# A decoder layer on eight cores: one transfer for the last column of x, an own norm turned through inverse roots, and fourteen places for raw weight chunks

## The chip, the cores and the metric

The kernel runs on the 8 cores of one Trainium2 chip, in float32 throughout. Each core computes one block of 128 tokens of the output; the cores don't talk to each other. The time is the device time of the slowest core, in microseconds (us).

## The reference, cut to what matters

Sequence 1024, model width 1024, inner width 2816, one layer:

```python
mod = silu(c) @ w_mod + b_mod; sh1, sc1, g1, sh2, sc2, g2, sh3, sc3, g3 = split(mod, 9)
h = norm(x, norm_ffn1) * (1 + sc1) + sh1
x = x + 0.5 * g1 * ((silu(h @ gate1) * (h @ up1)) @ down1)
h = norm(x, norm_mix) * (1 + sc2) + sh2
x = x + g2 * (concat(sliding_window_gqa(h), latent_attention(h)) @ w_o)
h = norm(x, norm_ffn2) * (1 + sc3) + sh3
x = x + 0.5 * g3 * ((silu(h @ gate2) * (h @ up2)) @ down2)
return norm(x, norm_final)          # norm(x, g) = x / sqrt(mean(x * x) + 1e-6) * g
```

## The kernel before

**Stages.** A core holds `x` turned (features on the partitions, 8 columns of 128 features by 1024 tokens) because its latent attention needs keys of every token. The first norm and first FFN run over all 1024 tokens, from about 30 to 720 us. Then come the second norm, the projections and attention (to about 833 us), whose queries are only the core's own 128 tokens. From there on only the own block is left: the own norm of `x2`, the second FFN and the final norm.

**Number format.** A weight chunk is 128x1024 float32 (512 KB). ScalarE rounds it to a high part (`hi2_part`, L1670 in the second FFN), VectorE subtracts to get the low part (`lo2_part`, L2240), and TensorE makes three matmuls (low x high, high x low, high x high) in the place of one exact one. In the rows these carry the names `w_hi`, `w_lo`, `h_hi`, `h_lo`, `uT_hi`, `uT_lo`.

**The second FFN** has 66 chunks in a fixed order (`STREAM2`): for each group `c` of inner columns (six groups, the first 256 wide, the others 512) the gate chunks, the up chunks, and then the down chunks of group `c - 1`; the down chunks of the last group end it. SyncE loads chunk `n` into raw place `n % 12` once chunk `n - 12` has been split (`lo2_split`); the split parts live in 6 places, freed when TensorE has used them (`w2_used`). The places lie in memory that earlier stages have left, and share their semaphores. A 512-wide chunk is 6 matmuls of 128x512, a 256-wide one 12 matmuls of 128x256. `turn_inner(c)` turns the product of group `c` by 4 transposes (L1219), `inner_hi` (ScalarE, L1719) and `inner_lo` (VectorE, L2293) split it, and `down2(c)` (L1229) uses it; the turn of the last group comes after the down chunks of the group before it.

**The own norm.** TensorE's last product of the mixer (`mix`, L1149) is summed over 8 values of `k` in two banks; VectorE adds it to the residual half by half (L2247, L2248), ScalarE squares each half, and after the sum, the square root and the reciprocal (`own_rstd`), VectorE writes `xn = x2 * own_rstd` (L2267), TensorE turns it by 8 transposes (L1193), ScalarE and VectorE scale and shift two columns each (L1692, L2271), and four columns at a time are split (L1697, L2274). The first gate matmul (L1212) waits for the first four.

**The first norm.** `x` arrives column by column; the last column comes as two halves (L622), each squared (L1401) and summed by TensorE (L772). `keep_warm` (L791) is made of matmuls whose result nobody reads: two before the sums, one after `spread(1)` (L805).

**The order** is written out by hand: one program for each engine, in the order in which it runs, with semaphore waits between them. There is no scheduler.

## Time and profile before

| | |
|---|---|
| runs | 957.86 and 958.79 us, median 958.33 us |
| profiled execution | 957.84 us; span 956.1 us on core 7, the slowest; the spans of the cores are 938.2, 941.3, 942.2, 942.5, 943.0, 939.8, 954.4, 956.1 us |
| granted TensorE clock (mean) | 0.97 to 0.975 on cores 0 to 5, 0.950 on core 6, 0.953 on core 7 |
| busy on core 7 | TensorE 96%, weight loads 78%, VectorE 73%, ScalarE 39%, GpSimd 16% |
| chain that ended last | TensorE 91%, VectorE 4%, DMA 1%, ScalarE 1% |

TensorE is busy nearly throughout, so the share of busy time says little about a change at the stages' edges: those have to be read from the chain of waits and the timeline. "Granted clock" is the share of full speed that the chip let TensorE run at.

### The profile page before, as it was taken

The page shows a single profiled execution, that of the slowest core. Times are in us where ns is not written, and L with a number is a line of the kernel's source. Part 1 is how long each engine was busy: PE and PEld are TensorE (multiplying, and loading weights), DVE is VectorE, ACT ScalarE, POOL GpSimd, SP SyncE. Part 2 cuts the span into 40 slices and gives each one's busy share as a digit, 9 for nine tenths or more (in the row PEclk, how much of TensorE's full clock was granted, in tenths as well). Part 3 has the DMA queues.
Part 4 walks back from the last instruction along what each step waited for, and adds up shares of the span by engine and source line. Part 5 has one row for each costly group of instructions (what it writes and reads, how often), then busy time and mean ns, then how long its engine had stood idle before and what let it go on. Part 6 is the DMA issues. An engine that isn't in the chain of part 4 may idle for free.

```text
span 956.1 us, 10655 instructions; the slowest of 8 cores (938.2 to 956.1 us)
## 1 busy us (share of the span) xinstructions
PE 920.4 (96%) x3950; PEld 741.3 (78%) x3950; DVE 695.5 (73%) x956; ACT 375.4 (39%) x590; POOL 156.1 (16%) x114
## 2 busy tenths in 40 slices
PE   4899999999999999999999999999999989989996
PEld 2587888888888888888888888888887765578885
DVE  4799846777676786767877758677688776378876
ACT  4433024341422414324133142331456455387773
POOL 0000065211212112112221121311236000000000
PEclk9999999999999999999999999999989999978889
DMA  8784611130332403324134142340434249159980
GB/s 256 258 250 148 132 45 45 44 110 23 122 122 88 165 34 111 132 72 152 63 102 141 28 173 67 107 155 23 136 104 150 96 156 306 67 171 341 321 289 22
DMA packets 34312, 127.32 MB, mean 133 GB/s; under 512 B 4130, under 2 KB 4306, under 8 KB 33748
## 3 DMA queue, kind: packets, MB, share of 16 engines
q1 hardware_dynamic: 33668, 123.48, 39.3%
q0 software_dynamic: 592, 3.16, 1.6%
q8 instruction: 31, 0.51, 0.2%
q14 instruction: 21, 0.17, 0.1%
HBM read 126.09 MB, written 2.11 MB: 134 GB/s over the span
## 4 chain that ended last, share of the span: by engine, by line
PE 91%; DVE 4%; DMA 1%; ACT 1%; issue 1%; SPq 1%; POOL 0%; DVEq 0%; ACTq 0%; POOLq 0%
PE ps L765 24%; PE ps L767 24%; PE ps L766 24%; PE ps L1212 7%; PE ps L1229 4%; PE ps L1149 1%; DMA x<-xT_in 1%; PE ps L772 1%; PE ps L1078 1%; PE ps L1081 1%; PE ps L805 1%; PE ps L960 1%; PE ps L1123 1%; PE ps L1107 0%; POOL acc L691 0%
## 5 line engine op out<-in xcount | busy, mean ns | idle before, releaser
L1964 DVE SCALAR_TENSOR_TENSOR x<-ps,gate_v,x 128x512 f32<-128x512 f32 x176 | 130.4, 748 | 49.0 <-PE ps L767 47.7
L1327 ACT ACTIVATE op_hi<-s_sums 128x512 fp32r<-128x512 f32 x72 | 44.6, 630 | 211.5 <-PE ps L767 94.9
L765 PE MATMUL ps<-h_lo,op_hi 128*128 128x512 f32 x288 | 114.7, 398 | 0.0
L766 PE MATMUL ps<-h_hi,op_lo 128*128 128x512 f32 x288 | 114.4, 397 | 0.0
L767 PE MATMUL ps<-h_hi,op_hi 128*128 128x512 f32 x288 | 114.3, 397 | 0.0
L765 PE MATMUL ps<-u_lo,op_hi 128*128 128x512 f32 x288 | 113.5, 394 | 0.0
L766 PE MATMUL ps<-u_hi,op_lo 128*128 128x512 f32 x288 | 113.0, 392 | 0.0
L767 PE MATMUL ps<-u_hi,op_hi 128*128 128x512 f32 x288 | 113.0, 392 | 0.0
L1826 DVE TENSOR_TENSOR op_lo<-s_sums,op_hi 128x512 fp32r<-128x512 f32 x72 | 58.5, 823 | 48.2 <-ACT op_hi L1327 48.2
L1826 DVE TENSOR_TENSOR op_lo<-w_raw,op_hi 128x512 fp32r<-128x512 f32 x90 | 73.2, 815 | 22.9 <-ACT op_hi L1327 21.7
L767 PE MATMUL ps<-t_hi,op_hi 128*128 128x512 f32 x216 | 86.2, 399 | 0.0
L766 PE MATMUL ps<-t_hi,op_lo 128*128 128x512 f32 x216 | 86.0, 398 | 0.0
L765 PE MATMUL ps<-t_lo,op_hi 128*128 128x512 f32 x216 | 85.9, 398 | 0.0
L1774 DVE CUSTOM_DVE_ANT_0 late_raw<-late_raw,c_act 128x1024 f32<-128x1024 f32 x48 | 59.5, 1241 | 23.7 <-DMA late_raw<-w_modT_in 23.7
L2240 DVE TENSOR_TENSOR w_lo<-raw_h,w_hi 128x1024 fp32r<-128x1024 f32 x51 | 61.7, 1223 | 20.6 <-ACT w_hi L1670 20.6
L1464 ACT ACTIVATE res<-ps 128x512 f32<-128x512 f32 x72 | 42.9, 595 | 67.4 <-PE ps L767 67.2
L726 POOL TENSOR_TENSOR s_sums<-w_raw 128x512 f32<-128x512 f32 x18 | 24.5, 1360 | 267.9 <-DMA w_raw<-wstream_in 249.2
L765 PEld LDWEIGHTS ps<-h_lo,op_hi 128*128 128x128 f32 x288 | 56.0, 194 | 11.5
L766 PEld LDWEIGHTS ps<-h_hi,op_lo 128*128 128x128 f32 x288 | 55.9, 194 | 11.5
L767 PEld LDWEIGHTS ps<-h_hi,op_hi 128*128 128x128 f32 x288 | 55.7, 193 | 11.6
L766 PEld LDWEIGHTS ps<-u_hi,op_lo 128*128 128x128 f32 x288 | 54.7, 190 | 11.7 <-issue 0.2
L765 PEld LDWEIGHTS ps<-u_lo,op_hi 128*128 128x128 f32 x288 | 54.7, 190 | 11.5 <-issue 0.2
(265 smaller groups left out, 1821.0 us busy)
## 6 DMA issues: line engine op xcount, KB each, us to landing
w_raw<-wstream_in SPq DMA_DIRECT2D x91, 512.0 KB, 5.4
raw_h<-wstream_in SPq DMA_DIRECT2D x51, 512.0 KB, 8.2
late_raw<-w_modT_in SPq DMA_DIRECT2D x48, 512.0 KB, 3.3
mod_raw<-w_modT_in SPq DMA_DIRECT2D x24, 512.0 KB, 5.9
x<-xT_in SPq DMA_DIRECT2D x7, 512.0 KB, 9.4
wo_hi<-wo_in SPq DMA_DIRECT2D x1, 3072.0 KB, 13.3
line_dram<-one_line_dram POOLq DMA_DIRECT2D x1, 1536.0 KB, 14.9
w_uq<-uq_in SPq DMA_DIRECT2D x1, 1024.0 KB, 7.6
```

What stands on the lines that cost most here:

```text
L726: nc.gpsimd.tensor_tensor(odd, raw_half(f1, 0), raw_half(f1, 1), ALU.add).then_inc(s_summed, 1)
L765: pe.matmul(psum, wh, al, start=start, stop=False, **group)
L766: pe.matmul(psum, wl, ah, start=False, stop=False, **group)
L767: return pe.matmul(psum, wh, ah, start=False, stop=stop, **group)
L1212: mm = pe.matmul(ps[:, bank, 0:w], hx[:, k, :], wx[:, s, cols], start=(k == 0 and term == 0), stop=(k == KC - 1 and term == 2))
L1229: return pe.matmul(ps[:, 2 + b, :], ux[:, c % 2, blk(t)], wx[:, n % SPLIT, half(b)], start=(c == 0 and t == 0 and term == 0), stop=(n == N ...
L1327: act.activation(op_hi[:, m % RING, :], op_source(i, m), ACT.Copy).then_inc(hi_split, 1)
L1464: act.activation(res[:, r, :], ps[:, bank, :], ACT.Copy).then_inc(copied, 1)
L1774: dve.tensor_tensor_reduce(out=late_raw[:], in0=late_raw[:], in1=c_act[:], scale=1.0, scalar=0.0, op0=ALU.mult, op1=ALU.add, accum_out=mod ...
L1826: dve.tensor_tensor(op_lo[:, m % RING, :], op_source(i, m), op_hi[:, m % RING, :].bitcast(F32), ALU.subtract).then_inc(lo_split, 1)
L1964: dve.scalar_tensor_tensor(out=x[:, d, half(h)], in0=ps[:, y_bank(i, n), :], scalar=gate_v[:, 0, d:d + 1], in1=x[:, d, half(h)], op0=ALU.m ...
L2240: dve.tensor_tensor(w_lo[:, n % SPLIT, :], raw2(n), w_hi[:, n % SPLIT, :].bitcast(F32), ALU.subtract).then_inc(lo2_split, 1)
```

## The change

It makes six edits.

1. The last column of `x` is one transfer; its squares are still made in halves.
2. `mix` for the last two values of `k` runs bank by bank, so the first bank is whole two matmuls earlier. One more unread matmul stands after `spread(1)`.
3. The own norm: in the place of `xn` and 8 transposes VectorE makes the diagonal matrix `inverse_diag` (the identity times `own_rstd`, 128x128) and TensorE multiplies `x2` by it, which turns and scales at once; two unread matmuls of 384 columns stand ahead of it. Columns are scaled, split and used in pairs, not in fours.
4. Fourteen raw places in the place of twelve; the two new ones lie where `x` was.
5. The turn of the last group stands ahead of the last down chunk of the group before it. In the last group ScalarE splits the turned group ahead of its table load, and VectorE multiplies after two `up` chunks and not after three.
6. The output: `x3 * gfin` is made ahead of the sum of squares, and the last step is one multiplication by the inverse root.

```diff
-RAW2 = 12
+RAW2 = 14
+RAW2_AT_X = RAW2_AT_H + RAW
-WARM_TOTAL, WARM_SPREAD = 2, 1
+WARM_NORM = 2
+WARM_TOTAL, WARM_SPREAD = 2, 2
...
-            for h in range(NH2):
-                sp.dma_start(x[:, KC - 1, half(h)], xT[:, KC - 1, half(h)]).then_inc(last_x_landed[h], 16)
+            load_x(KC - 1)
...
+                if n == RAW2_AT_X:
+                    sp.wait_ge(x_turned, 2)
                 if n >= RAW2:
                     sp.wait_ge(lo2_split, n - RAW2 + 1)
...
-                mix(6)
-                mix(7)
+                for b in range(2):
+                    for k in (KC - 2, KC - 1):
+                        mix(k, (b,))
...
             def turn_normed():
-                pe.wait_ge(xn_done, 1)
                 pe.wait_ge(pt_act, NU)
                 pe.wait_ge(pt_dve, NU)
+                for _ in range(WARM_NORM):
+                    pe.matmul(ps[:, 5, 0:3 * P], ones, consts[:].rearrange("p c j -> p (c j)"), start=True, stop=True)
+                pe.wait_ge(inverse_diag_done, 1)
                 for k in range(KC):
-                    tr = pe.transpose(ps[:, 4 + k // 2, blk(k % 2)], xn[:, blk(k)], ident)
+                    if k == KC - 2:
+                        pe.wait_ge(h2_act, 1)
+                        pe.wait_ge(h2_dve, 1)
+                    tr = pe.matmul(x2_row(k), x2[:, blk(k)], inverse_diag[:], start=True, stop=True)
...
                     for n in rows:
+                        if c == NG - 2 and n == rows[-1]:
+                            turn_inner(NG - 1)
...
-                turn_inner(NG - 1)
                 down2(NG - 1)
...
+                for j in range(KC // 2):
+                    k = 2 * j
+                    act.wait_ge(x2_turned, j + 1)
+                    act.activation(h2_f[:, k, :], x2_row(k), ACT.Identity, scale=scale_v[:, 2, k:k + 1],
+                                   bias=mod[:, 6 * KC + 2 * k:6 * KC + 2 * k + 1]).then_inc(h2_act, 1)
+                    act.wait_ge(h2_act, j + 1)
+                    act.wait_ge(h2_dve, j + 1)
+                    act.activation(h2_hi[:, k:k + 2, :], h2_f[:, k:k + 2, :], ACT.Copy).then_inc(h2_hi_done, 1)
...
                     if c == NG - 1:
+                        inner_hi(c - 1)
                         load_table(ACT.Sqrt, 1)
...
+                dve.wait_ge(gate_spread, 2)
                 token_inverse(1, x2_std_done)
-                dve.tensor_scalar(xn[:], x2[:], own_rstd[:, 1:2], None, ALU.mult).then_inc(xn_done, 1)
+                dve.tensor_scalar(inverse_diag[:], ident, own_rstd[:, 1:2], None, ALU.mult
+                                  ).then_inc(inverse_diag_done, 1)
...
+                odd_row(0)
+                for j in range(1, KC // 2):
+                    odd_row(j)
+                    low_rows(j - 1)
+                low_rows(KC // 2 - 1)
...
+                    step(dve.tensor_tensor(x3[:, half(h)], x3[:, half(h)], x2[:, half(h)], ALU.add), x3_done)
+                    ins = dve.tensor_tensor(y_out[:, half(h)], x3[:, half(h)], gfin_b[:, half(h)], ALU.mult)
+                step(ins)
...
-                    dve.scalar_tensor_tensor(out=y_out[:, half(h)], in0=x3[:, half(h)], scalar=own_rstd[:, 2:3],
-                                             in1=gfin_b[:, half(h)], op0=ALU.mult, op1=ALU.mult
-                                             ).then_inc(out_ready, 1)
+                    dve.tensor_scalar(y_out[:, half(h)], y_out[:, half(h)], own_rstd[:, 2:3], None, ALU.mult
+                                      ).then_inc(out_ready, 1)
```

The order of instructions on VectorE at the own norm, from the reciprocal on (`consts` is the identity, `h_f`, `h_hi` and `h_lo` are the scaled columns and their parts). Before:

```order
L2257 RECIPROCAL own_rstd<-own_std 128x1
L2267 TENSOR_SCALAR xn<-x_160,own_rstd 128x1024
L2271 TENSOR_SCALAR h_f<-ps,scale_v,mod 128x128 x2
L2274 TENSOR_TENSOR h_lo<-h_f,h_hi 128x512
L2271 TENSOR_SCALAR h_f<-ps,scale_v,mod 128x128 x2
L2274 TENSOR_TENSOR h_lo<-h_f,h_hi 128x512
```

After the change:

```order
L2269 RECIPROCAL own_rstd<-own_std 128x1
L2278 TENSOR_SCALAR inverse_diag<-consts,own_rstd 128x128
L2284 TENSOR_SCALAR h_f<-ps,scale_v,mod 128x128 x2
L2290 TENSOR_TENSOR h_lo<-h_f,h_hi 128x256
L2284 TENSOR_SCALAR h_f<-ps,scale_v,mod 128x128
L2290 TENSOR_TENSOR h_lo<-h_f,h_hi 128x256
L2284 TENSOR_SCALAR h_f<-ps,scale_v,mod 128x128
L2290 TENSOR_TENSOR h_lo<-h_f,h_hi 128x256 x2
```

The scaling of 1024 elements has become one of 128, and each split of four columns (512) two splits of two (256).

ScalarE at the end of the second FFN, from the silu of the last group on. Before:

```order
L1711 ACTIVATE sil_163<-ps 128x512
L1703 ACT_TABLE_LOAD
L1703 ACTIVATE table_scratch<-eps 128x1
L1670 ACTIVATE w_hi<-w_raw 128x1024
L1719 ACTIVATE uT_hi<-ps 128x512
L1670 ACTIVATE w_hi<-raw_h 128x1024 x6
L1719 ACTIVATE uT_hi<-ps 128x512
```

After the change:

```order
L1722 ACTIVATE sil_164<-ps 128x512
L1730 ACTIVATE uT_hi<-ps 128x512
L1714 ACT_TABLE_LOAD
L1714 ACTIVATE table_scratch<-eps 128x1
L1683 ACTIVATE w_hi<-raw_h 128x1024 x6
L1683 ACTIVATE w_hi<-w_raw 128x1024
L1730 ACTIVATE uT_hi<-ps 128x512
```

The split of the turned group before the last (`uT_hi`) has moved ahead of the table load; all chunks stand behind it.

TensorE at the same place, at the end of the down chunks of group 4 (`u` is the product of the last group, turned by the four 128x128 rows). Before:

```order
L1229 MATMUL ps<-w_lo,uT_hi 128x512 x2
L1229 MATMUL ps<-w_hi,uT_hi 128x512 x2
L1229 MATMUL ps<-w_hi,uT_lo 128x512 x2
L1229 MATMUL ps<-w_lo,uT_hi 128x512 x2
L1229 MATMUL ps<-w_hi,uT_hi 128x512 x2
L1219 MATMUL ps<-consts,u_159 128x128 x4
```

After the change:

```order
L1246 MATMUL ps<-w_lo,uT_hi 128x512 x2
L1246 MATMUL ps<-w_hi,uT_hi 128x512 x2
L1236 MATMUL ps<-consts,u_160 128x128 x4
L1246 MATMUL ps<-w_hi,uT_lo 128x512 x2
L1246 MATMUL ps<-w_lo,uT_hi 128x512 x2
L1246 MATMUL ps<-w_hi,uT_hi 128x512 x2
L1246 MATMUL ps<-w_hi,uT_lo 128x512
```

The four transposes now stand ahead of the last chunk, that is of six matmuls.

## Rows read from the trace of the kernel before

**Rows 1.** Windows, 100 to 700 us, of core 0, then core 7; columns below.

```profile
100.00:700.00 600.00, 600.00 (x2648) 496.62 (x2647) 440.19 (x613) 199.16 (x343) 138.48 (x97) 1.00 0.29 96
...
100.00:700.00 600.00, 600.00 (x2592) 496.59 (x2591) 428.50 (x597) 192.34 (x331) 128.99 (x92) 0.97 0.29 96
```

The columns of such a row: the window and its length; busy us of TensorE, its weight loads, VectorE, ScalarE and GpSimd, each with its records; the granted clock; the DMA engines' busy share; GB/s.

**Rows 2.** Timeline of the first norm: start, us, engine, line, operation, count, [idle before].

```profile
23.50 1.16 ACT L1401 ACTIVATE first_squares<-x 128x512 f32<-128x512 f32 x2 [3.44 <-DMA x<-xT_in]
...
24.81 3.55 PE L772 MATMUL ps<-consts,first_squares 128*128 128x1 f32 x16
...
31.78 1.57 PE L791 MATMUL ps<-zeros,consts 128*128 128x512 f32 x2
34.72 0.47 PE L765 MATMUL ps<-h_lo,ring_hi 128*128 128x512 f32 x1 [1.36 <-DVE h_lo L1894]
```

**Rows 3.** The chain that ended last, own norm and second FFN: start, us, what.

```profile
837.48 0.77 DVE xn L2267
...
838.29 1.04 PE ps L1193 x4
...
839.36 0.74 DVE h_f L2271 x2
...
840.18 0.64 ACT h_hi L1697
...
840.85 0.70 DVE h_lo L2274
...
841.68 13.60 PE ps L1212 x72
...
917.00 6.30 PE ps L1229 x24
...
929.60 0.52 PE ps L1219 x4
...
943.37 5.81 PE ps L1229 x24
```

**Rows 4.** Windows around the start and the end of the second FFN, core 7.

```profile
842.00:844.00 2.00, 2.00 (x11) 2.00 (x11) 0.99 (x3) 1.73 (x3) 0.00 (x0) 0.50 0.00 0
852.00:854.00 2.00, 2.00 (x9) 1.69 (x8) 2.00 (x3) 1.45 (x3) 0.00 (x0) 0.81 1.02 305
928.00:930.00 2.00, 2.00 (x12) 1.67 (x11) 1.65 (x2) 1.43 (x2) 0.00 (x0) 0.81 0.22 88
930.00:932.00 2.00, 2.00 (x9) 1.66 (x9) 0.44 (x1) 1.97 (x4) 0.00 (x0) 0.85 0.00 0
```

**Rows 5.** Timeline of VectorE at the end of the mixer.

```profile
831.80 1.23 DVE L2240 TENSOR_TENSOR w_lo<-raw_h,w_hi 128x1024 fp32r<-128x1024 f32 x1 [0.71 <-ACT w_hi L1670]
833.22 0.69 DVE L2247 TENSOR_TENSOR x<-ps,gate_b 128x512 f32<-128x512 f32 x1 [0.19 <-PE ps L1149]
```

**Rows 6.** Timeline: two splits 256 wide, then eight transposes and eight float32 matmuls.

```profile
856.77 0.38 ACT L1719 ACTIVATE uT_hi<-ps 128x256 fp32r<-128x256 f32 x1
...
858.04 0.42 DVE L2293 TENSOR_TENSOR uT_lo<-ps,uT_hi 128x256 fp32r<-128x256 f32 x1
...
811.99 1.09 PE L1107 MATMUL ps<-consts,p_sb 128*128 128x128 f32 x8 [0.32 <-DVE p_sb L2196]
...
814.64 1.95 PE L1123 MATMUL ps<-pt_sb,c_tok 128*128 128x128 f32 x16
```

**Rows 7.** Timeline of ScalarE, then VectorE, from the last group's silu on.

```profile
930.26 1.28 ACT L1703 ACT_TABLE_LOAD   x1
...
931.66 1.05 ACT L1670 ACTIVATE w_hi<-w_raw 128x1024 fp32r<-128x1024 f32 x1
...
938.48 3.49 DVE L2240 TENSOR_TENSOR w_lo<-raw_h,w_hi 128x1024 fp32r<-128x1024 f32 x3
942.62 0.69 DVE L2293 TENSOR_TENSOR uT_lo<-ps,uT_hi 128x512 fp32r<-128x512 f32 x1 [0.65 <-ACT uT_hi L1719]
```

**Rows 8.** Timeline of VectorE, the last two output instructions.

```profile
952.14 1.42 DVE L2317 SCALAR_TENSOR_TENSOR y_out<-x,own_rstd,gfin_b 128x512 f32<-128x512 f32 x2
```

More of the change, by code:

```diff
@@ L314, in sem @@
             return ctx.enter_context(nc.semaphore(name))
-        x_landed = [sem(f"x_landed{j}") for j in range(KC - 1)]
-        last_x_landed = [sem(f"last_x_landed{h}") for h in range(NH2)]
+        x_landed = [sem(f"x_landed{j}") for j in range(KC)]
         c_landed = sem("c_landed")
@@ L1139, in up_values, with mix @@
                           ).then_inc(uv_ready, 1)
-            def mix(k):
+            def mix(k, banks=range(2)):
                 if k == 0:
@@ L1147, in mix @@
                 w = wo_hi[:, k, :] if k < SPLIT else wo_lo[:, k - SPLIT, :]
-                for b in range(2):
+                for b in banks:
                     mm = pe.matmul(ps[:, 2 + b, :], oT[:, k, :], w[:, half(b)], start=(k == 0), stop=(k == KC - 1))
@@ L1152, in mix @@
                         mm.then_inc(mixed, 1)
[L1153 removed]
+                if k < KC - 2:
                     mm.then_inc(mix_ready, 1)
@@ L1206, in rows2 @@
                         k = j * per + kk
-                        if what == "gate" and c == 0 and k % 4 == 0:
-                            pe.wait_ge(h2_lo_done, k // 4 + 1)
+                        if what == "gate" and c == 0 and k % 2 == 0:
+                            pe.wait_ge(h2_lo_done, k // 2 + 1)
                         cols = slice(kk * w, (kk + 1) * w)
@@ L1389, in first_norm @@
             def first_norm():
-                for c in range(KC - 1):
+                for c in range(KC):
                     act.wait_ge(x_landed[c], 16)
@@ L1394, in first_norm @@
                         act.wait_ge(squares_added, max(c - SQUARE_SLOTS, 1))
-                    act.activation(first_squares[:, c % SQUARE_SLOTS, :], x[:, c, :], ACT.Square
-                                   ).then_inc(first_squared, 1)
-                c = KC - 1
-                act.wait_ge(squares_added, c - SQUARE_SLOTS)
-                for h in range(NH2):
-                    act.wait_ge(last_x_landed[h], 16)
-                    act.activation(first_squares[:, c % SQUARE_SLOTS, half(h)], x[:, c, half(h)], ACT.Square
-                                   ).then_inc(first_squared, 1)
+                    for part in (slice(0, T),) if c < KC - 1 else (half(0), half(1)):
+                        act.activation(first_squares[:, c % SQUARE_SLOTS, part], x[:, c, part], ACT.Square
+                                       ).then_inc(first_squared, 1)
                 for h in range(NH2):
@@ L2297, in second_ffn @@
                 for c in range(NG):
-                    for n in chunks2("gate", c):
+                    gate, up = chunks2("gate", c), chunks2("up", c)
+                    for n in gate[:-1]:
                         lo2_part(n + SPLIT)
-                    if c >= 1:
+                    if c == NG - 1:
                         inner_lo(c - 1)
-                    up = chunks2("up", c)
-                    for n in up[:-1]:
+                    lo2_part(gate[-1] + SPLIT)
+                    if 1 <= c < NG - 1:
+                        inner_lo(c - 1)
+                    before = up[:-1] if c < NG - 1 else up[:2]
+                    for n in before:
                         lo2_part(n + SPLIT)
                     multiply2(c)
-                    lo2_part(up[-1] + SPLIT)
+                    for n in up[len(before):]:
+                        lo2_part(n + SPLIT)
                     for n in chunks2("down", c - 1) if c >= 1 else ():
```

54 lines of the change are left out of this document (25 added, 29 removed).

## The prediction

> **What bounds the kernel now.** I first read the windows over the long middle stage on two cores [rows 1]. In 600 us TensorE is busy for all 600 us on both, and core 7, which sets the time, has a granted clock of 0.97 where core 0 has 1.00. None of the six edits touches this stretch: what they can move lies at the start, at the own norm, in the second FFN and at its end. Then I read the chain of waits from the own norm on [rows 3]. TensorE works through the second FFN without a gap from 841.68 us, so a term counts there only if it brings the first gate matmul forward, changes TensorE's rate, or shortens the two stretches in which it stands: from the norm to 841.68 us, and from the end of the down chunks to 943.37 us. For the rate I read windows [rows 4]: 0.50, the lower of the two levels (1.2 GHz), right after the first gate matmul; 0.81 once transfers take the whole of the DMA engines; 0.81 still at 928 to 930 us, where the transfers end, and back to full speed (2.4 GHz) within the next window, whose mean is 0.85. The timelines of the first norm [rows 2], of VectorE at the end of the mixer [rows 5] and of the end of the second FFN [rows 7, 8] give the rest.
>
> All is summed on core 7 against the profiled execution's own 957.84 us; the median of the two runs shown is 958.33 us, 0.49 us above it.
>
> **Edit 1 and the extra unread matmul: nothing.** The two half squares start together, 1.16 us for both from 23.50 us [rows 2], so the second half had landed by about 24.0 us. TensorE takes up these sums at 24.81 us without idle time ahead, since it is still at the earlier ones. The squares of one whole transfer would begin at 24.0 us at the latest, and the first would be done at about 24.6 us. The extra matmul stands behind one that ends at 33.35 us, and TensorE then idles 1.36 us until 34.72 us. The matmul there took 1.57 us; one more takes between half of that, if the clock has risen, and all of it, so its cost is between 0 and 0.2 us. For both together I take 0, with 0.3 us of gain and 0.7 us of loss as ends, for a transfer that lands that much sooner or later.
>
> **Edit 2, bank by bank: 0.15 us.** The first bank comes two matmuls earlier, but VectorE is at a low part from 831.80 to 833.03 us, and the residual begins at 833.22 us [rows 5]. So 0.19 us is the most there is, and 0 the least, because the second bank is not earlier. I take 0.15.
>
> **Edit 3, the norm: 0.53 us, then 1.38 us, then 0.9 us.**
> - `xn` takes 0.77 us for 1024 columns [rows 3]. No row shows 128 columns from this memory: an eighth of it, 0.10 us, is one end and the 0.42 us of a 256-wide split [rows 6] the other. I take 0.24 us, nearer the low end because fixed cost is what is left. This saves 0.53 us, and the diagonal is ready at 838.25 - 0.15 - 0.53 = 837.57 us.
> - From there to the first gate matmul it took 841.68 - 838.25 = 3.43 us: 1.04 for four transposes, 0.74 for two columns, 0.64 and 0.70 for splits of four columns, the rest hand-overs [rows 3]. Now: eight float32 matmuls take 1.95 us at full clock, so a pair 0.49; one column on each engine at once, 0.42 (half of 0.74, and some for ScalarE); splits of two columns 0.38 and 0.42 [rows 6]; hand-overs 0.34 as the gaps in rows 3 add up. That is 2.05 us and saves 1.38. First gate matmul at 839.62 us, 2.06 us earlier.
> - The gate group then runs at the pace of ScalarE, which scales a column and splits a pair: 0.42 + 0.38 + 0.08 = 0.88 us for each of three more pairs. With 0.75 us for the last six matmuls (half-wide, at the rate of 5.81 / 24 for a full one) it ends at about 843.0 us. Before, the first three groups (48 half-wide and 24 full-wide matmuls, worth 48 full ones) took 13.60 us; at 5.81 / 24 = 0.242 us they would have taken 11.6, and the 2.0 us between went to the low clock and the start of the 0.81. The 36 left after the first group take 8.7 us at full clock and 9.45 at 6.30 / 24 [rows 3]. I take 9.3, since TensorE gets dense earlier and 0.81 should come in earlier by about as much. End of the third group: 852.3 us, not 855.28. That is 2.95 us in all, 0.9 beyond the start.
> - What covers it: the unread matmuls run in the 2.6 us in which TensorE stood idle (two of 384 columns, about 1.3 us), and the chunks wait already split, up to the sixth. The later ones come from ScalarE, which ends this norm only about 1.3 us earlier and then has a table load; VectorE should hand over chunk 7 about 1.6 us ahead of its use. If that cover is gone, TensorE waits there, and up to 1.6 us of the 2.95 go.
>
> **Edit 4, fourteen places: 0.1 us.** The chain shows no wait for a transfer in the second FFN [rows 3], so two more places buy nothing in the steady part. They bring the last transfer forward by two chunk times, 2 x 6.30 / 4 = 3.15 us. If the clock's return hangs on the transfers' end, it falls 1.15 us before the last gate group ends (929.60 us) where it fell 2.0 us behind, which is worth 1.15 x (1 - 0.242 / 0.2625) = 0.1 us. Behind 929.60 us it is worth nothing, because VectorE sets the pace there (next edit). Ends: 0 and 0.4.
>
> **Edit 5, the last turn: 0.65 us.** VectorE's low parts end at 938.48 + 3.49 = 941.97 us, and only then come the two splits of the turned group, of which VectorE's starts at 942.62 us [rows 7]. With the turn six matmuls earlier ScalarE's split is done in time. VectorE still has all its low parts first: ScalarE's next chunk starts 0.6 us later behind the moved `uT_hi`, and VectorE has that 0.6 us split already behind it, so the low parts still end at 941.97 us relative to the rest. The split follows at once, 0.65 us earlier, and TensorE still idles about 0.9 us. Ends: 0.3 and 1.4, the whole idle time.
>
> **Edit 6, the output: 0.5 us.** The two last instructions take 1.42 us [rows 8]. A one-input multiplication took 0.77 us for 1024 columns [rows 3], so one of 512 between 0.38 and 0.75; I take 0.45 and 0.40, and the extra product runs beside ScalarE's squares. The second half is ready 0.57 us sooner; I take 0.5 for what reaches the last transfer. Ends: 0 and 0.65.
>
> **Sum.** 0.15 + 0.53 + 1.38 + 0.9 + 0.1 + 0.65 + 0.5 = 4.2 us, so 953.6 us; by the median 954.1. I forecast 953.8 us.
>
> **Rivals.**
> - *The clock falls as before* (chance 0.2). The unread matmuls are short, and behind the diagonal come thin stretches of 0.5 us. For it: rows 4 show 0.50 after the idle norm. Against: idle time falls from 2.6 us to under 1. Then a pair of turning matmuls costs 1.04 (four passes at the pace of the transposes in rows 3), the first gate matmul comes 1.5 us earlier, not 2.06, and nothing beyond that is won: 1.5 + 0.1 + 0.65 + 0.5 = 2.75, or 955.1 us.
> - *The granted clock of the middle stage gets worse on the slow cores* (chance 0.12). Place: cores 6 and 7, 100 to 700 us. Nothing there is edited, but the start of the stage shifts against the other cores, and why core 7 has 0.97 and core 0 has 1.00 no row tells. Price: 600 us of dense matmuls, so 6.2 us for each 0.01. It decides from 0.007 on: at 0.96 the time is 953.6 + 6.2 = 959.8 us, slower than before.
> - *The same the other way* (chance 0.08): at 0.98 the time is about 947.5 us.
> - *Turning by a float32 matmul costs four transposes* (chance 0.05). Eight transposes take 1.09 us and eight float32 matmuls 1.95, a ratio of 1.8 [rows 6]. If the new ones took four, a pair would cost 1.09 us and not 0.49, the first would be 0.6 us later and the pace 1.09, not 0.88: 1.2 us less gained, 954.8 us. The Trainium skill ("TensorE: Matmul & The Clock Gate", Terms) says that the transpose mode is four times as fast for float32; rows 6 say 1.8, and I go by them.
> - *The edits do not do what they say* (chance 0.05): ScalarE's table load starves TensorE at chunk 7 and the last turn waits for `u`, which leaves 2.06 + 0.5 and gives 955.3 us.
>
> The forecast itself has the remaining 0.5. The range takes in its bounds (951.5 to 955.5) and the small rivals and part of the slower one: 950.5 to 957.8 us. All cases but extreme ones lie within 2% (19 us) of the time before, about what a measurement of this kernel can tell from no change: faster by more 0.01, within 0.97, slower by more 0.02.
>
> **What would show it.** In the changed profile: the first gate matmul about 2.05 us behind the end of `inverse_diag`; a granted clock of 1.00 where it was 0.50; from the first gate matmul to the end of the third group 12.7 us (it was 13.60 up to the last matmul's start); the chain still without a transfer in the second FFN, and the last transfer two chunks earlier; TensorE idle about 0.9 us ahead of the last down chunks; the last two instructions at 0.45 and 0.40 us. The forecast is wrong if the middle stage's clock moves by more than 0.005 on core 7, or if TensorE waits for a split chunk between the first and the third group.

## The result and the profile after

The changed kernel takes 954.48 us (median of 12 runs, 953.28 to 955.66) where the kernel before, run beside it, takes 958.5 us. The ratio is 0.9954, with a 95% interval from 0.9942 to 0.9966: about 4.4 us less, within 2%. The ratio compares only runs in which neither half of the chip had a lowered clock (one run of the kernel before took 1046 us), so it is not the quotient of the two medians. The profiled execution took 954.71 us. Core 7 is the slowest again, its span is 952.9 us (956.1 before), and the median of die 0 (cores 0 to 3) is 936.6 us (941.7).

Windows of the changed kernel on core 7. The columns are those of [rows 1]; the last three are granted clock, DMA share and GB/s.

```profile
core 7: us, PE busy (x) PEld busy (x) DVE busy (x) ACT busy (x) POOL busy (x), PEclk, DMA share, GB/s
100.00:700.00 600.00, 600.00 (x2586) 496.89 (x2585) 427.34 (x595) 192.10 (x330) 129.76 (x92) 0.97 0.29 96
842.00:844.00 2.00, 2.00 (x17) 1.91 (x17) 1.05 (x4) 1.97 (x5) 0.00 (x0) 1.00 0.00 0
842.00:850.00 8.00, 8.00 (x56) 7.42 (x56) 6.20 (x8) 7.94 (x11) 0.00 (x0) 1.00 0.41 112
852.00:854.00 2.00, 2.00 (x10) 1.65 (x9) 2.00 (x3) 2.00 (x4) 0.00 (x0) 0.81 0.82 252
924.00:926.00 2.00, 2.00 (x10) 1.65 (x9) 1.65 (x2) 1.09 (x2) 0.00 (x0) 0.81 0.48 195
926.00:928.00 2.00, 2.00 (x11) 1.71 (x10) 1.65 (x2) 1.54 (x2) 0.00 (x0) 0.81 0.00 0
928.00:930.00 2.00, 2.00 (x9) 1.65 (x9) 0.99 (x2) 1.97 (x4) 0.00 (x0) 0.90 0.00 0
```

The middle stage has 0.97 as in [rows 1], but 2586 recorded matmuls in these 600 us where it had 2592. Behind the norm the clock is 1.00 where [rows 4] show 0.50. It is 0.81 from 850 us on, while the transfers take most of the DMA engines, and it comes back within the window from 928 us, 3 to 4 us after the last transfer.

The own norm on core 7, all engines in order of time (start, duration, engine, line, operation, then in brackets the idle time before and who ended it):

```profile
838.31 0.16 DVE L2269 RECIPROCAL own_rstd<-own_std 128x1 f32<-128x1 f32 x1 [0.43 <-ACT own_std L1694]
838.51 0.28 DVE L2278 TENSOR_SCALAR inverse_diag<-consts,own_rstd 128x128 f32<-128x128 f32 x1
...
838.85 2.05 PE L1210 MATMUL ps<-inverse_diag,x 128*128 128x128 f32 x16 [0.65 <-DVE inverse_diag L2278]
839.60 0.46 ACT L1705 ACTIVATE h_f<-ps,mod,scale_v 128x128 f32<-128x128 f32 x1 [0.42 <-PE ps L1210]
...
840.11 0.42 ACT L1709 ACTIVATE h_hi<-h_f 128x256 fp32r<-128x256 f32 x1
...
840.56 0.42 DVE L2290 TENSOR_TENSOR h_lo<-h_f,h_hi 128x256 fp32r<-128x256 f32 x1
...
841.13 0.36 PE L1229 MATMUL ps<-w_hi,h_lo 128*128 128x256 f32 x1 [0.23 <-DVE h_lo L2290]
...
841.91 0.30 PE L1229 MATMUL ps<-w_hi,h_lo 128*128 128x256 f32 x1
...
842.72 0.35 PE L1229 MATMUL ps<-w_hi,h_lo 128*128 128x256 f32 x1
...
843.50 0.31 PE L1229 MATMUL ps<-w_hi,h_lo 128*128 128x256 f32 x1
```

The diagonal takes 0.28 us, and the first gate matmul starts at 841.13 us, 2.34 us behind its end. The four pairs then come 0.78 to 0.81 us apart.

The chain of waits from there on (start, time, engine, what is written, line, count):

```profile
841.13 12.01 PE ps L1229 x72
...
921.15 6.30 PE ps L1229 x24
...
931.11 1.96 DVE w_lo L2252 x2
...
935.20 4.54 DVE w_lo L2252 x4
...
940.40 5.78 PE ps L1246 x24
```

72 matmuls take 12.01 us (13.60 in [rows 3]) and the steady part 6.30 us for each 24, as before. No transfer is in the chain. VectorE's low parts stand in it up to 939.74 us, and `uT_lo` behind them up to 940.36. There the last turn is seen, again on all engines:

```profile
937.79 0.70 PE L1236 MATMUL ps<-consts,u 128*128 128x128 f32 x4
...
938.52 0.60 ACT L1730 ACTIVATE uT_hi<-ps 128x512 fp32r<-128x512 f32 x1 [0.98 <-PE ps L1236]
938.52 1.22 DVE L2252 TENSOR_TENSOR w_lo<-w_raw,w_hi 128x1024 fp32r<-128x1024 f32 x1
...
939.37 0.70 PE L1246 MATMUL ps<-w_hi,uT_hi 128*128 128x512 f32 x2
939.66 0.69 DVE L2314 TENSOR_TENSOR uT_lo<-ps,uT_hi 128x512 fp32r<-128x512 f32 x1
...
940.40 0.50 PE L1246 MATMUL ps<-w_hi,uT_lo 128*128 128x512 f32 x1 [0.34 <-DVE uT_lo L2314]
```

The turned group is there at 938.5 us and `uT_hi` at 939.1, but VectorE is at its last low part until 939.7 us. So `uT_lo` (L2314) is what TensorE waits for, as forecast. Its idle time ahead of the last 24 matmuls is 0.34 us, where the kernel before had 1.42 us and the forecast left 0.9.

The end, with SyncE's queue:

```profile
949.01 0.16 DVE L2269 RECIPROCAL own_rstd<-own_std 128x1 f32<-128x1 f32 x1 [0.36 <-ACT own_std L1694]
949.21 0.88 DVE L2348 TENSOR_SCALAR y_out<-y_out,own_rstd 128x512 f32<-128x512 f32 x2
949.72 0.82 SPq L688 DMA_DIRECT2D out<-y_out  x2
```

I measured eight stretches in each trace, each from one event to the next, on the core's own time. Core 7 of both kernels, in us:

| stretch | before | after | gained | forecast |
|---|---|---|---|---|
| start to the last value matmul of the mixer (L1138, now L1148) | 830.12 | 831.37 | -1.25 | 0 |
| to the sum of squares of the own norm | 6.64 | 6.35 | 0.29 | 0.15 |
| end of the reciprocal to the first gate matmul | 4.24 | 2.66 | 1.58 | 1.91 |
| to the end of the third group | 13.43 | 11.84 | 1.59 | 0.9 |
| to the end of the last gate group | 74.32 | 74.31 | 0.01 | 0.1 |
| to the first of the last 24 down matmuls | 13.94 | 13.12 | 0.82 | 0.65 |
| these 24 | 5.80 | 5.77 | 0.03 | 0 |
| to the end of the span | 6.88 | 6.69 | 0.19 | 0.5 |

From the start of the sum of squares to the reciprocal's end it takes 0.75 us in place of 0.68. The stretches from the mixer on gave 4.5 us. The first stretch, in which of the edits only the first and the extra unread matmul lie, took 1.25 us of it back in this execution, though its first norm ended 0.37 us sooner (the first matmul behind its idle time starts at 34.34 us, 34.72 in [rows 2]). That leaves the 3.2 us by which the spans differ.

### The profile page after: what moved, and what is told of

It is laid out like the page before. It is cut to its first block, busy times and chain, and to the rows that moved or that the text cites. A ratio compares the mean times of both kernels' runs of the same rounds, so it can differ in the third digit from the quotient of the medians.

```text
span 952.9 us, 10692 instructions; the slowest of 8 cores (935.7 to 952.9 us)
## 1 busy us (share of the span) xinstructions
PE 923.1 (97%) x3964; PEld 743.2 (78%) x3964; DVE 696.1 (73%) x960; ACT 375.3 (39%) x592; POOL 156.9 (16%) x114
## 4 chain that ended last, share of the span: by engine, by line
PE 90%; DVE 5%; ACT 2%; DMA 1%; issue 1%; SPq 1%; POOL 0%; DVEq 0%; ACTq 0%; POOLq 0%
PE ps L775 24%; PE ps L777 24%; PE ps L776 24%; PE ps L1229 7%; PE ps L1246 3%; DMA x<-xT_in 1%; PE ps L1159 1%; PE ps L782 1%; DVE w_lo L2252 1%; PE ps L1088 1%; PE ps L1091 1%; PE ps L815 1%; PE ps L970 1%; PE ps L1133 1%; PE ps L1117 0%
## 5 line engine op out<-in xcount | busy, mean ns | idle before, releaser
L1838 DVE TENSOR_TENSOR op_lo<-w_raw,op_hi 128x512 fp32r<-128x512 f32 x90 | 75.3, 837 | 26.6 <-ACT op_hi L1345 25.5
L2252 DVE TENSOR_TENSOR w_lo<-raw_h,w_hi 128x1024 fp32r<-128x1024 f32 x45 | 54.0, 1223 | 22.2 <-ACT w_hi L1683 22.1
L776 PEld LDWEIGHTS ps<-h_hi,op_lo 128*128 128x128 f32 x288 | 55.9, 194 | 11.5
L777 PEld LDWEIGHTS ps<-h_hi,op_hi 128*128 128x128 f32 x288 | 55.7, 194 | 11.5
L776 PEld LDWEIGHTS ps<-u_hi,op_lo 128*128 128x128 f32 x288 | 54.7, 190 | 11.5 <-issue 0.2
```

The source lines that it names most:

```text
L776: pe.matmul(psum, wl, ah, start=False, stop=False, **group)
L777: return pe.matmul(psum, wh, ah, start=False, stop=stop, **group)
L1838: dve.tensor_tensor(op_lo[:, m % RING, :], op_source(i, m), op_hi[:, m % RING, :].bitcast(F32), ALU.subtract).then_inc(lo_split, 1)
L2252: dve.tensor_tensor(w_lo[:, n % SPLIT, :], raw2(n), w_hi[:, n % SPLIT, :].bitcast(F32), ALU.subtract).then_inc(lo2_split, 1)
```

## The experiments

My theory: the new norm holds 3.2 us (1.6 in the chain, 1.6 because the clock does not fall), the last turn 0.8, the output and the mixer's order the rest. The rivals: the unread matmuls do nothing, or do it all; the fourteen places feed the gain; the clock in the second FFN is tied to transfers. The kernels ran on three further chips, those of one group side by side on one chip. The middle stage of cores 6 and 7 differs from chip to chip by more than the change is worth (the last value matmul of core 7 starts at 830 us on the first chip, at 858 us on one of the others), and the second FFN runs at 0.81 on some cores and at 1.00 on others. So most of what follows is read by stretch, in the profile of all eight cores, and total times only between kernels of one chip.

### First group, on the second chip: what holds the gain

**The changed kernel again.**

> The changed kernel once more, unaltered, beside the others. Theory: 954.5 us, ratio 0.995 to the kernel before. In its trace on core 7 the tail stages repeat within 0.1 us: 2.32 us from the end of inverse_diag to the first gate matmul, 12.0 us for the 72 gate and up matmuls behind it. The stretch from 100 to 700 us, which no edit touches, is the only place that may move by 1 us or more. Rival: the stages of the norm themselves scatter by 0.5 us or more from one execution to the next, so that what I read in the first trace is chance.

**Without the unread matmuls.**

```diff
-WARM_NORM = 2
+WARM_NORM = 0
```

> The changed kernel without the two unread matmuls ahead of the turn. Theory (the idle time makes the clock fall, and the unread matmuls hold it): granted clock 0.50 from about 838 to 845 us; four turning matmuls take about 1.4 us where they took 0.72; the 72 matmuls behind them 13.4 to 13.8 us, not 12.0; about 2.2 us longer than the control, 956.7 us. Rival (the float32 matmuls of the turn are work enough by themselves, or the clock does not fall in so short a gap): clock 1.00, 12.0 us, within 0.3 us of the control.

**Twelve places** (`RAW2 = 12`, no `raw2_x`, no wait for `x_turned` on SyncE).

> The changed kernel with twelve places for raw chunks in place of fourteen. Theory (the clock's return hangs on the end of the transfers): the last raw transfer ends about 3 us later against the end of the last gate group, the clock comes back about 2 us behind that end where it now comes back 1.5 us behind; cost 0.1 us, at most 0.4. No wait for a transfer in the chain. Rival (the return hangs on something else): clock's return unmoved, 0.0 us. Second rival (the places cover late transfers): TensorE waits on ScalarE's split for a transfer, 0.5 us or more.

**The kernel before with the new own norm alone.**

```diff
+WARM_NORM = 2
-        xn = sb("xn", [P, D], F32, diag_at)
+        inverse_diag = sb("inverse_diag", [P, P], F32, diag_at)
...
(turn_normed, ScalarE's and VectorE's own_norm, and the gate's wait in pairs as in the change)
```

> The kernel before with the own norm of the change alone (diagonal of inverse roots, float32 turning matmuls in pairs, two unread matmuls ahead). Theory: it holds 1.6 us (reciprocal to first gate matmul) + 1.6 us (72 matmuls in 12.0 us) = 3.2 us of the gain, so about 955.3 us, ratio 0.9966; the other five edits are the remaining 1 us. The prediction's own terms give 2.8 us. Rival: the gain comes from edits that feed the chunks (fourteen places), and this kernel stalls at chunk 7 or later, 1.6 us or less gained, 956.9 us or more.

Medians: 967.8 us before, 962.5 the changed kernel, 963.45 without the unread matmuls, 962.45 with twelve places, 963.11 with the norm alone. The changed kernel's runs fall in two heaps, 952.3 to 952.7 and 962.4 to 964.1 us. In the three runs near 952 us cores 6 and 7 took 946 to 951 us, in the others 958 to 962. So these medians rank nothing below 10 us. The stretches do, means over eight cores (the kernel before was not traced on this chip, so its row is from the first):

| kernel | reciprocal to gate | three groups | last gate group to last down group | end |
|---|---|---|---|---|
| before (first chip) | 4.02 | 13.57 | 13.77 | 7.03 |
| changed (first chip) | 2.66 | 11.69 | 13.12 | 6.72 |
| changed again | 2.65 | 11.49 | 13.63 | 6.69 |
| without unread matmuls | 2.91 | 12.01 | 13.66 | 6.85 |
| norm alone | 2.66 | 11.49 | 15.24 | 6.98 |

From the reciprocal to the gate the stretch repeats within 0.01 us on every core. The three groups repeat within 0.4 us, as 0.81 sets in sooner or later within them (11.5 to 11.9 us for the changed kernel in both traces). The norm alone has both means of the changed kernel beside it: **the 3.2 us belong to edit 3**, and the places for chunks have no part in them. Without the unread matmuls the clock fell to 0.50 on cores 0 and 4 only. Core 0 and core 7 of that kernel between the norm and the gate group:

```profile
core 0: us, PE busy (x) PEld busy (x) DVE busy (x) ACT busy (x) POOL busy (x), PEclk, DMA share, GB/s
821.00:823.00 2.00, 0.23 (x2) 0.26 (x3) 0.61 (x3) 1.77 (x5) 0.00 (x0) 1.00 0.23 92
823.00:825.00 2.00, 2.00 (x13) 2.00 (x13) 1.15 (x3) 1.44 (x5) 0.00 (x0) 0.61 0.00 0
...
core 7: us, PE busy (x) PEld busy (x) DVE busy (x) ACT busy (x) POOL busy (x), PEclk, DMA share, GB/s
843.00:847.00 4.00, 2.02 (x16) 1.89 (x17) 2.00 (x7) 3.22 (x9) 0.00 (x0) 1.00 0.12 50
870.00:900.00 30.00, 30.00 (x120) 25.02 (x119) 24.39 (x23) 21.24 (x23) 0.00 (x0) 0.81 1.01 341
```

Core 0 took 3.26 and 12.62 us for the two stretches, core 7 2.72 and 11.87. I had expected the fall on all cores. The unread matmuls are worth 0.8 us on the mean of the cores and up to 1.8 on one. Part of that is not the fall itself: cores 1 and 5, the neighbours of 0 and 4, kept 1.00, but 0.81 set in 5.9 and 6.6 us behind their first gate matmul, where it was 9 us or more on cores 2, 3, 6 and 7, and their three groups took 12.3 and 12.2 us.

The last turn shows more here than on the first chip. With the clock at 0.81 up to the end it took 15.24 us with the old order (norm alone) and 13.66 us with the new one (twelve places, core 7): 1.58 us.

What I had not looked for: in the changed kernel six of the eight cores ran the second FFN at full clock. First core 5, then core 7:

```profile
core 5: us, PE busy (x) PEld busy (x) DVE busy (x) ACT busy (x) POOL busy (x), PEclk, DMA share, GB/s
850.00:930.00 80.00, 80.00 (x315) 66.49 (x315) 62.66 (x57) 54.74 (x58) 0.00 (x0) 0.81 0.77 258
...
850.00:930.00 80.00, 80.00 (x369) 66.37 (x368) 74.29 (x70) 68.36 (x74) 0.00 (x0) 1.00 0.98 322
```

Both cores are on one die, with the same instructions, TensorE dense in both; at 1.00 the stretch up to the end of the last gate group takes 64.3 us, at 0.81 it takes 74.3. At 1.00 a chunk is used up every 1.36 us (6 matmuls of 0.227), which would take 385 GB/s, and the transfers of core 7 moved 322. So the stock of loaded chunks shrinks, and behind the last gate group the transfers bind. With twelve places core 0 waits for them at the end (who waited for whom, in us, how often, the longest):

```profile
engine line waited for: us in total, times, longest us
...
ACT w_hi L1680 <- DMA raw_h<-wstream_in: 5.2, 11, 0.8
...
PEld ps L1243 <- DVE uT_lo L2311: 3.9, 2, 3.5
PE ps L1243 <- DVE uT_lo L2311: 3.1, 1, 3.1
```

From the end of the third group to the last matmul, cores 0 to 3 took 85.8 to 88.5 us (mean 87.7) with twelve places and 83.1 to 86.2 (mean 84.0) with fourteen: **edit 4 is worth 3.7 us at full clock, and nothing readable at 0.81** (cores 4 and 5, at 0.81 in both, differ by less than 0.1 us). It is one trace of each, and the 3.7 us hold what follows from the wait: with twelve places the clock fell to 0.50 for 3.4 us on cores 0, 1 and 2 before the end, with fourteen on core 3 alone.

At full clock it is thus the second rival of the expectation that came about: the chunks wait for transfers. On the cores at 0.81 neither of its first two theories held. The clock did not come back later there, it did not come back at all: core 7 had 0.81 past its last matmul, to 956.0 us, and its last transfer ended near 933 us. So on this chip the clock's return does not hang on the end of the transfers.

### Second group, on the third chip: the turn, the idle time, the transfers

**The kernel before with two unread matmuls.**

```diff
             def turn_normed():
-                pe.wait_ge(xn_done, 1)
                 pe.wait_ge(pt_act, NU)
                 pe.wait_ge(pt_dve, NU)
+                for _ in range(2):
+                    pe.matmul(ps[:, 5, 0:3 * P], ones, consts[:]..., start=True, stop=True)
+                pe.wait_ge(xn_done, 1)
```

> The kernel before with two unread matmuls of 384 columns ahead of its own turn, and nothing else. It tells apart what the unread matmuls and what the new turn give. Theory (the fall to 0.50 comes from TensorE's idle time behind the gate's matmuls; what stands in that idle time does not matter): granted clock 1.00 through the norm, from the end of the reciprocal to the first gate matmul 3.85 us (it was 4.24 on core 7 and 3.85 on cores that were still at full clock then), the three groups behind it 12.0 to 12.4 us where they took 13.4; 1.4 us less than before, 957 us. Rival (two short matmuls do not hold the clock, the 2 us of thin transposes do away with it): 0.50 comes back behind the transposes, at most 0.4 us gained.

988.17 us against 988.77 us before, 0.6 us. The clock still fell to 0.50 on seven of eight cores; here core 0, where it fell, and core 7, where it did not:

```profile
core 0: us, PE busy (x) PEld busy (x) DVE busy (x) ACT busy (x) POOL busy (x), PEclk, DMA share, GB/s
824.00:830.00 6.00, 2.74 (x15) 2.26 (x15) 3.26 (x9) 4.22 (x11) 0.00 (x0) 0.83 0.00 0
830.00:832.00 2.00, 2.00 (x12) 2.00 (x11) 1.74 (x3) 2.00 (x3) 0.00 (x0) 0.50 0.00 0
...
core 7: us, PE busy (x) PEld busy (x) DVE busy (x) ACT busy (x) POOL busy (x), PEclk, DMA share, GB/s
866.00:872.00 6.00, 3.65 (x29) 3.27 (x29) 3.71 (x7) 4.70 (x9) 0.00 (x0) 1.00 0.00 0
872.00:876.00 4.00, 4.00 (x33) 3.90 (x32) 3.68 (x4) 3.97 (x5) 0.00 (x0) 1.00 0.47 138
```

The three groups took 12.8 to 14.5 us on the seven, 12.16 on core 7. My theory falls: unread matmuls alone do not hold the clock on most cores, while the new turn alone did on six of eight cores (four of eight in its second trace, below). For all cores it took both.

**Transposes in place of the turning matmuls.**

```diff
-                    tr = pe.matmul(x2_row(k), x2[:, blk(k)], inverse_diag[:], start=True, stop=True)
+                    tr = pe.transpose(x2_row(k), x2[:, blk(k)], ident)
```

> The changed kernel with its eight float32 turning matmuls replaced by transposes of x2 against the identity: the own inverse root is left out of the own norm, so it prices the turn alone. Theory (a float32 matmul takes 1.8 times a transpose): the first pair is 0.15 to 0.25 us shorter, so the first gate matmul comes 2.1 us behind the end of inverse_diag instead of 2.33; the pace of the pairs, 0.79 us, stays, because ScalarE sets it. Rival (the float32 matmul sets the pace): the pace falls to 0.6 us and the three groups end 0.7 us or more sooner. Second rival (the turn as transposes lets the clock fall): 0.50 behind it.

On all eight cores 2.37 to 2.39 us where the float32 matmuls give 2.65 (0.27 less, a little over what was expected), and the three groups 11.68 us on the mean, no shorter. ScalarE sets the pace of the pairs; the matmul turn costs 0.27 us once, and it saves `xn`, which took 0.77 us [rows 3], for a diagonal of 0.28.

**No transfer behind the fourteenth chunk.** The expectation has 58 loads left out; it is 52, of 66 chunks.

```diff
-            for n in range(N_SECOND):
+            for n in range(RAW2):
...
-                if n >= RAW2:
-                    sp.wait_ge(lo2_split, n - RAW2 + 1)
```

> The changed kernel with no transfer of a raw chunk behind the fourteenth: the splits of the second FFN read the same fourteen chunks again, so it leaves out 58 of the loads and nothing else. Theory A (0.81 comes from dense TensorE work together with saturated transfers): granted clock 1.00 from the third group on, 64 us instead of 74.3 us for the stretch up to the end of the last gate group, about 943 us. Theory B (0.81 comes from dense TensorE work on all cores of the chip, whatever the transfers do): 0.81 as before, 74.3 us, 954 us. A die at 1.00 beside one at 0.81 in the same execution speaks for B with a share of chance, and against both as a rule.

Neither theory (973.7 us on the median; most of the distance to the expected time is the middle stage of cores 6 and 7 on this chip). Cores 0 to 3 took 65.4 us for the stretch of 74.3, nearly all of it at 1.00, and on the same chip no run of another kernel had its second FFN at 1.00 on cores 0 to 5 (none of 92 pairs in the table below). But cores 4 to 7 took 70.3 to 70.8 us, their clock going up and down with no transfer under way:

```profile
core 0: us, PE busy (x) PEld busy (x) DVE busy (x) ACT busy (x) POOL busy (x), PEclk, DMA share, GB/s
840.00:850.00 10.00, 10.00 (x42) 8.29 (x41) 10.00 (x11) 7.88 (x9) 0.00 (x0) 0.89 0.00 0
...
890.00:900.00 10.00, 10.00 (x45) 8.28 (x45) 9.55 (x10) 7.62 (x9) 0.00 (x0) 1.00 0.00 0
...
core 4: us, PE busy (x) PEld busy (x) DVE busy (x) ACT busy (x) POOL busy (x), PEclk, DMA share, GB/s
840.00:850.00 10.00, 10.00 (x41) 8.36 (x40) 10.00 (x11) 8.27 (x11) 0.00 (x0) 0.81 0.00 0
850.00:860.00 10.00, 10.00 (x45) 8.29 (x44) 8.78 (x9) 7.85 (x9) 0.00 (x0) 0.91 0.00 0
890.00:900.00 10.00, 10.00 (x42) 8.34 (x41) 8.08 (x9) 7.35 (x9) 0.00 (x0) 0.81 0.01 2
```

So on this chip 0.81 came more often with the transfers than without them, and they are not needed for it; the changed kernel's control, at 1.00 with the transfers running, shows that they do not suffice either.

**High parts first, last turn earlier**, on top of the change.

```diff
-                        for term, (hx, wx) in enumerate(((h2_lo, w_hi), (h2_hi, w_lo), (h2_hi, w_hi))):
+ (gate, c == 0: for each pair of k wait h2_hi_done, the two h2_hi terms of both, then wait h2_lo_done, the h2_lo terms)
...
-                        if c == NG - 2 and n == rows[-1]:
+                        if c == NG - 2 and n == rows[-2]:
                             turn_inner(NG - 1)
...
+                        if n + SPLIT == N_SECOND - 1:      # ScalarE, ahead of the last w_hi
+                            inner_hi(NG - 1)
...
+                        if n + SPLIT == N_SECOND - 2:      # VectorE, ahead of the last two w_lo
+                            inner_lo(NG - 1)
```

> The changed kernel with two further edits. The first gate group multiplies the high parts of a pair (two of three terms) as soon as the high part is there, and the low part last; the last turn stands ahead of the last but one down chunk, and the splits of the turned group ahead of the last splits of chunks. Theory: first gate matmul 0.45 us nearer to the reciprocal (2.2 where it was 2.66), the end of the three groups 0.3 to 0.4 us sooner in all; from the end of the last gate group to the last down group 12.6 us where it was 13.12 (13.5 where it was 13.66, if the clock is still 0.81 there). Sum 0.5 to 0.9 us below the changed kernel, 953.7 us. Rival: the pace of ScalarE in the pairs sets the end of the first group, so the earlier start is given back (0.0 us), and TensorE finds a split chunk late in the last group (13.12 or more).

981.51 us against 988.77 us before on this chip. The changed kernel itself did not run on this chip; the numbers in brackets are those of its trace on the first. On all eight cores: 2.20 us from the reciprocal to the gate (2.66), the three groups 11.7 us as before (so the earlier start is not given back), 12.3 us on the mean to the last down group (13.12), and that group 5.60 us.

### Third group: is it faster, and is the clock chance?

> The changed kernel again, unaltered, to stand beside the next two on one chip. Theory: ratio 0.995 to the kernel before; on each core 2.65 us from the reciprocal's end to the first gate matmul and 11.5 to 11.9 us for the three groups, as in both traces so far; whether the second FFN runs at 0.81 or 1.00 (74.3 or 64.3 us up to the end of the last gate group) is not foretold by anything in the kernel and may differ from core to core. Rival: the stages of the norm move with the chip too.

> The kernel with the high parts first and the earlier last turn, timed beside the changed kernel. In its first trace the first gate matmul came 2.20 us behind the reciprocal's end (2.66 in the changed kernel), the three groups took as long as before (11.8), the stretch from the last gate group's end to the last down group 12.3 us (13.12), the last down group 5.60 us (5.74). Theory: 0.46 + 0.8 + 0.15 = 1.4 us below the changed kernel, ratio 0.9985 between the two. Rival: the parts before the second FFN give that back, or it was the state of that chip; then the two are within 0.3 us.

> The changed kernel without the two unread matmuls once more, since in the first trace the clock fell to 0.50 on two of eight cores only. Theory: it is a matter of chance from core to core; 1 to 4 of the 8 cores show 0.50 behind the norm and lose 1.5 to 2 us there, the others lose 0.07 us, so the mean time is 0.1 to 0.6 us above the changed kernel's. Rival: a fixed set of cores (0 and 4) falls each time. Second rival: the unread matmuls do nothing and the fall was chance in the first trace; no core shows 0.50.

On this, the fourth chip, the median of the kernel before is 967.98 us (13 of its 16 runs lie at 966.6 to 969.7), of the changed kernel 950.98, of the one with high parts first 949.33, and without unread matmuls 964.83. A ratio of 1.0036 (1.0009 to 1.0064) for the changed kernel and one of 1.0181 (1.0137 to 1.0225) without the unread matmuls compare them with two other runs of the kernel before alone (947.2 and 948.7 us). In these two cores 6 and 7 took 941 to 945 us with a mean clock of 0.97, as cores 0 to 5 did, so they seem not to have had the lower clock in the middle stage that they have in every run of the changed kernel there; the two ratios say nothing of the edits. High parts first against the changed kernel: all its runs but one (1056 us) lie at 948.3 to 949.7, and all of the changed kernel but two (962 and 1041 us) at 949.7 to 953.2. The difference of the medians, 1.65 us, is near the 1.4 expected, and on both chips that it ran on it beats the kernel before too (by 7.3 us on the third). Its gain at the last turn is there at 1.00 (11.85 us, 13.1 in the control) and not where the clock stays at 0.81 (13.66 in both). Nor did the return hang on the transfers' end on this chip: on core 0 of high parts first they end in the first of these two windows, and the second is 10 us on.

```profile
907.79:908.79 1.00, 1.00 (x6) 0.82 (x5) 0.79 (x1) 0.49 (x2) 0.00 (x0) 0.81 0.30 123
...
918.79:919.79 1.00, 1.00 (x6) 0.75 (x5) 1.00 (x2) 0.73 (x1) 0.00 (x0) 0.81 0.00 0
```

Without the unread matmuls four cores fell to 0.50 this time (0, 2, 4, 6), two of them new: chance from core to core, as expected, with a preference for the even one of a pair. What the expectation missed is the rest of the kernel. I counted over all runs, but for pairs with a span over 955 us, the pairs of cores (0 and 1, 2 and 3, 4 and 5) with a mean clock of 0.985 or more, which only those reach whose second FFN is at 1.00:

| kernel | second chip | third | fourth | first |
|---|---|---|---|---|
| before | 0 of 29 | 0 of 31 | 0 of 46 | |
| without unread matmuls | 0 of 21 | | 0 of 20 | |
| before, with unread matmuls | | 0 of 27 | | |
| transposes in place of the matmuls | | 0 of 10 | | |
| norm alone | 16 of 33 | | | |
| twelve places | 13 of 23 | | | |
| changed kernel | 15 of 24 | | 14 of 31 | 0 of 39 |
| high parts first | | 0 of 24 | 20 of 22 | |
| no transfers behind the 14th | | 8 of 12 | | |

Kernels in which the clock falls to 0.50 on some core behind the own norm (the first three rows) have no such pair in 174. The others have them on the second and fourth chips; on the first and third they have none either (0 of 73), but for the kernel without transfers. Cores 6 and 7, which set the time, are not in the table, because their middle stage lowers the mean too. Their spans say the same with one exception. On the fourth chip they took 945 to 951 us in 10 of 11 runs of the changed kernel and in all 8 with high parts first, and 958 us or more in all 7 without unread matmuls. On the second, one run of 8 without unread matmuls (942.05 us) has them at a clock of 0.994 and 0.988, so a kernel of the first rows can have the second FFN at 1.00. The link is strong and not a rule. Cores 6 and 7 of the first trace without unread matmuls both kept 1.00 through the norm and still had 0.81 afterwards (rows of core 7 stand above), so the fall of a core's own clock or of its neighbour's is not the cause. Whether the fall on other cores is, or the depth of the idle time itself, stays open, as does what separates the chips.

## Why the forecast held

The total was forecast at 953.8 us and came to 954.48. Point by point:

- **Edit 1 and the extra unread matmul, 0.** From ScalarE's squares of the last column to the first matmul behind the idle time took 11.22 us before and 10.75 after on core 7, and in other kernels 11.30 and 10.44 without the edit, 10.52 and 11.18 with it. Nothing stands out of that scatter.
- **Edit 2, 0.15.** Mis-sized: 0.29 us (6.64 to 6.35), on every core and in every kernel with the edit. It is more than the bound of 0.19: the residual now starts at 834.19 us, 0.09 us before the recorded end of the low part ahead of it.
- **Edit 3, diagonal, 0.53.** 0.28 us where 0.24 was taken; a gain of 0.49.
- **Edit 3, the chain, 1.38.** Mis-sized: 2.34 us and not 2.05. I took a turning pair as a quarter of eight matmuls that follow each other without a gap (0.49 us). Alone, from its start to ScalarE's, it takes 0.75 us. The run with transposes puts 0.27 us of that on the float32 matmul. A column took 0.46 us on ScalarE and a split 0.42, each 0.04 more than taken. The gain was 1.1.
- **Edit 3, the clock, 0.9.** Right in its mechanism and mis-sized: 1.59. The pace of the pairs is 0.79, not 0.88. And the 36 matmuls behind the first group took 8.7 us and not 9.3, because I had drawn the rate at full clock from 5.81 us for 24 [rows 3]. That row was no clean one, as it holds the whole length of its last matmul: at 1.00 the control's matmuls start 0.227 us apart, not 0.242, and it takes 64.3 us where 0.81 takes 74.3. The forecast's reason was half of it: the unread matmuls do not hold the clock by themselves.
- **Edit 4, 0.1.** The clock came back 1.5 us behind the last gate group and not 1.15 ahead of it, so the term is 0 here. Against that group's end the last transfer came about 1.5 us sooner, where the forecast moved it by 3.15, and the return only 0.5 us. That the return hangs on the transfers' end fits the first chip roughly and fails on the second and fourth, where 0.81 outlasts them. The ends, 0 and 0.4, left out the case that mattered: at full clock it is 3.7 us. I read from [rows 4] that TensorE is clocked at 0.81 in this stage and did not ask whether the transfers would follow at 1.00.
- **Edit 5, 0.65.** Mechanism and place as said (`uT_lo` behind the last low part). 0.82 us with the clock's return, 1.58 without it. The forecast saw the 0.65 us that VectorE stood idle; TensorE's idle time shrank by 1.08 us.
- **Edit 6, 0.5.** Mis-sized: 0.47 us nearer to the last matmul at VectorE's end, as forecast, but 0.19 us at the end of the span. SyncE's two stores end their issue 0.45 us behind VectorE (0.37 before), and from there to the end of the span it is 2.32 us (2.12 before). Both halves are now ready nearly together; that this makes the second transfer longer was not tested. In the kernel with the norm alone the stretch is 6.98, in the changed kernel 6.69: 0.2 to 0.3.
- **The rivals.** The clock did not fall. The middle stage took 1.6 us more on core 7 in the profiled execution, less than the 0.007 at which the slower rival decides, and this is what brought 4.5 us of terms down to 3.2 there; over 12 runs it averages to less, as the ratio shows. The turn by matmul gave 0.27 us away, not 1.2. The Trainium skill ("TensorE: Matmul & The Clock Gate", Terms) speaks of a factor of four for the transpose mode on float32; on the chip the swap of eight of them was worth 0.27 us on the first pair and nothing at the end of the groups.

The terms missed in both directions (low by 0.14, 0.69 and 0.17, high by 0.33, 0.1 and 0.3), and a good part of the total's closeness is that they cancel. And the total holds for the first chip: on the fourth the same change took 17 us off the median, by a mechanism that the forecast doesn't contain: without its unread matmuls, and with the second FFN at 0.81, the change took 3.2 us off there, and nearly all of the other 14 came with the full clock.

## What to carry to other kernels

Price a matmul that others wait for by the time from its start to its reader, not by its share of a dense row of matmuls. Where a stage runs at a reduced clock, ask what would bind it at full clock (here the transfers: two more places were worth 3.7 us there, and nothing at 0.81), since another chip may grant it. And in a stretch where TensorE waits for a norm, shorten the idle time from both ends: a diagonal of the inverse roots in place of the scaled tile, and unread matmuls ahead of it.

## What the hardware showed

- The changed kernel's second FFN ran at 0.81 on all cores of the first chip nearly throughout. It was at 1.00 on all but one pair of neighbouring cores (4 and 5) in the trace on the second, and on two pairs of four in that on the fourth. Behind the own norm both cores of a pair went to 0.81 within 0.3 us of each other on their own time, in every trace (at 850.3 and 850.1 us on cores 6 and 7 of the changed kernel). The level is worth 10 us of 74.
- The value agrees with a rule of the Trainium skill ("TensorE: Matmul & The Clock Gate", Part 1), which has a current limit take the whole die to 13/16 of full speed (0.81) while several of its cores run dense matmuls. The rows here differ from it in two ways: cores 5 and 7 of one die had 0.81 and 1.00 from 850 to 930 us of their own time, and in the middle stage, dense on all eight cores, cores 0 to 5 have a mean of 1.00 over 600 us.
- At 0.81 matmuls of 512 columns start 0.2625 us apart, at 1.00 0.227 us: 1.16 times as fast, where the ratio of the clocks is 1.23.
- Cores 6 and 7 have a lower clock in the middle stage in nearly all runs on every chip seen: 0.97 on core 7 on the first, 0.95 on the second and fourth and 0.91 on the third. From the first chip to the third that is about 28 of the 30 us by which the time of the kernel before grows (958 to 989). It is no steady level but spells of 0.81 between stretches at 1.00: in the traces on the second and fourth chips one spell of 158 to 162 us from 155 to 158 us on, on the third many of 15.2 us, on the first many of 4 to 9 us.
